# Two low parts of the value weights, made around the rotation instead of after it, in a kernel of two transformer blocks

## The chip, the cores and the metric

The kernel runs on one core of one Trainium2 chip. Its metric is the device time of one execution in microseconds (us). A core has five engines that run their own instruction streams: TensorE (PE; the loading of its weights is listed apart as PEld), VectorE (DVE), ScalarE (ACT), GpSimd (POOL) and SyncE (SP), which here only issues transfers. They wait for each other through semaphores.

## The reference, cut to what matters

Two blocks follow each other on 512 rows of 1024 numbers (and 16 learned rows ahead of them). The first block has two layers; in each, one large product gives a short convolution's inputs, and per head the queries, keys, values and gates of a retention:

```
proj = xn @ w_in[l] + b_in[l]
c_h, c_b, c_c, c_z, r_q, r_k, r_v, r_z, g_a, g_b = jnp.split(proj, split_at, axis=-1)
...
qf = _rope(q.astype(jnp.float32).reshape(Bsz, T, H, dk), pos)
kf = _rope(k.astype(jnp.float32).reshape(Bsz, T, H, dk), pos) * (dk ** -0.5)
...
s = jnp.einsum('bhnd,bhmd->bhnm', qi, ki) * intra_dec
intra = jnp.einsum('bhnm,bhmv->bhnv', s, vi)
...
return jnp.concatenate([x1 * cos - x2 * sin, x1 * sin + x2 * cos], axis=-1)   # _rope
```

There are 4 heads with 256 query and key columns and 512 value columns. The second block is a gated linear attention and a feed-forward layer that picks, for each row, 8 times 16 of 16384 experts and gathers their rows of `peer_u` and `peer_v` from memory.

## The kernel before, in words

The rows are worked in two halves of 256 (the first with the 16 learned rows, 272 in all). Each half goes through layer 0, layer 1 and the second block. So there are four passes over the heads, called here pass 0 and 1 (layers 0 and 1 of the first half) and pass 2 and 3 (the same of the second half). During passes 2 and 3 the first half's experts are worked beside the layers: GpSimd issues gathers, VectorE takes a dot product for each gathered row (line 1506, tile US), TensorE sums rows of `peer_v` (line 691). How many such pieces stand between two products is laid down when the program is built.

Weights come in pieces of 128x1024 numbers, called halves, numbered in the order of use, into one of 6 buffers RAW. ScalarE copies a half in a rounded type to WH, its high part (line 1033). VectorE takes RAW minus WH, rounded the same way, its low part, to WL (line 1471). WH and WL have 4 buffers each. A product is three matrix products: high by high, high by low, low by high (lines 614 to 616 where the weights are loaded into the array, lines 634 to 636 where they are streamed; "stationary" in the first case, the rows of the input in the second). SyncE loads RAW ahead and waits for the low part of the half whose buffer it fills.

In a head, TensorE's order is: four products of one half each for queries and keys (`mm_qk`); the previous head's result turned (`turn_rows`, line 735); for n = 0, 1 a block of values of two halves each (`product_rows`, 48 matrix products; in the first half of the rows a short product of the learned rows stands ahead of each, line 654); the previous head's output product (`out_rows`, four halves, tiles RH and RL); the scores (lines 764 and 772); the gate (four halves); scores by values (line 793). If the head's four query and key halves are H to H+3, the two blocks of values use H+4, H+5 and H+6, H+7.

VectorE follows in its own order, written by hand. Its helper makes low parts up to a number, and a product of one half asks for two halves ahead:

```
def splits(upto):
    while low[0] < min(upto, 2 * HALVES):
        ...
        dve.wait_ge(*sig("hi_done").at(j))
        e.tensor_tensor(WL[:, j % NSPLIT, :], RAW[:, j % NRAW, :], f32(WH[:, j % NSPLIT, :]),
                        ALU.subtract).then_inc(*sig("lo_done").by(j))
def take(n=1):
    half[0] += n
    splits(half[0] + 2)
```

So after the four query and key products the low parts up to H+5 are made. Then come `turn_rows` of the head before (line 1797 and 1805 write Z, ScalarE copies Z to RH, line 1810 makes RL), `rope` (the rotation, lines 1835 to 1843, which ends with `rot_done`), and `values`, whose first `take(2)` makes H+6 and H+7; then the bias is added to the first block (line 1861, tile VV), the next `take(2)` makes H+8 and H+9, and line 1861 follows for the second block. `product_rows` on TensorE waits for both low parts of its block. ScalarE makes the high part of H+6 at the last of the four query and key products, and that of H+7 after its copy to RH. The four banks of the product memory are used in turn, and a product waits until the user of its bank four products before has been read: the adds of line 1861 (VV) and, from the second head on, of line 1822 (YB) free banks so.

Of the kernel before, what the change touches and what calls it, by code (L numbers as in the profile page):

```python
# [330 lines left out]
def two_blocks(nc, d):  # L331
    with ExitStack() as ctx:
        signals, counts = {}, {}

        def sig(name, step=1):
            if name not in signals:
                shared = COUNTED_IN.get(name, name)
                if shared not in counts:
                    counts[shared] = Count(ctx.enter_context(nc.semaphore(shared)))
                signals[name] = Signal(name, counts[shared], step)  # L340
            return signals[name]

        def dma(name):
            return sig(name, 16)
# [181 lines left out]
        def f32(x):  # L526
            return x.bitcast(F32)

        def shape_of(p):

            g, l = divmod(p, DEPTH)
            return g, l, NM if p == 1 else 0, WA if g == 0 else 256, NM if g == 0 else 0
# [920 lines left out]
        def vector_program(dve):  # L1453
            e = dve.e
            follow, low, half = Follow(beats), [0], [0]
            step = sig("dve_step")

            def after_own():
                dve.wait_ge(*step.latest())

            def splits(upto):

                while low[0] < min(upto, 2 * HALVES):
                    j = low[0]
                    low[0] += 1
                    if j - HALVES in KEPT:
                        continue
                    if j - NSPLIT in KEPT:
                        dve.wait_ge(*dma(f"low_kept{j % NSPLIT}").at(j - NSPLIT))
# [8 lines that stand above are left out]
            def beat():  # L1478
                experts(follow.more())

            def product_T():
                take()
                beat()
# [304 lines left out]
            def turn_rows(p, h):  # L1788
                g, l, lo, W, xo = shape_of(p)
                dve.wait_ge(*sig("z_done").at(p, h, 3))  # L1790
                dve.wait_ge(*dma("gng_in").at(p))
                for jj in (0, 2):
                    i = banks.of(sig("zn_done"), p, h, jj + 1)
                    dve.wait_ge(*sig("mm_turn").at(p, h, jj))
                    for j in (jj, jj + 1):
                        c = 256 * (j % 2)
                        e.scalar_tensor_tensor(out=Z[:, j, xo:W], in0=PS[:, i, c:c + 256],
                                               scalar=GNG[:, 4 * h + j:4 * h + j + 1], in1=Z[:, j, xo:W],
                                               op0=ALU.mult, op1=ALU.mult).then_inc(*sig("zn_done").by(p, h, j))
                    beat()  # L1800
                if p == 0:
                    i = banks.of(sig("zm_done"), p, h)
                    dve.wait_ge(*sig("mm_turn").at(p, h, 4))
                    for j in range(4):
                        t = e.scalar_tensor_tensor(out=Z[:, j, 0:NM], in0=PS[:, i, NM * j:NM * j + NM],
                                                   scalar=GNG[:, 4 * h + j:4 * h + j + 1], in1=Z[:, j, 0:NM],
                                                   op0=ALU.mult, op1=ALU.mult)
                        t.then_inc(*(sig("zm_done").by(p, h) if j == 3 else step.by()))
                dve.wait_ge(*sig("rh_done").at(p, h))
                e.tensor_tensor(RL[:, :, lo:W], Z[:, :, lo:W], f32(RH[:, :, lo:W]), ALU.subtract).then_inc(  # L1810
                    *sig("rl_done").by(p, h))
# [13 lines left out]
            def rope(p, h):  # L1825
                g, l, lo, W, xo = shape_of(p)
                one, two = QK[:, 0:4:2, 0:W], QK[:, 1:4:2, 0:W]
                cos = CS[:, 0, 0:W].unsqueeze(1).broadcast_to([128, 2, W])
                sin = CS[:, 1, 0:W].unsqueeze(1).broadcast_to([128, 2, W])
                r_a, r_b, r_c = RP[:, 0, :, 0:W], RP[:, 1, :, 0:W], RP[:, 2, :, 0:W]  # L1830
                dve.wait_ge(*sig("qk_done").at(p, h, 3))
                dve.wait_ge(*dma("cs_in").at(p))
                if h > 0:
                    dve.wait_ge(*sig("mm_turn").at(p, h - 1, 4 if p == 0 else 2))
                e.tensor_tensor(r_a, one, cos, ALU.mult).then_inc(*step.by())
                e.tensor_tensor(r_b, two, sin, ALU.mult).then_inc(*step.by())
                e.tensor_tensor(r_c, one, sin, ALU.mult).then_inc(*step.by())
                after_own()
                e.tensor_tensor(one, r_a, r_b, ALU.subtract).then_inc(*step.by())
                after_own()  # L1840
                e.tensor_tensor(r_a, two, cos, ALU.mult).then_inc(*step.by())
                after_own()
                e.tensor_tensor(two, r_c, r_a, ALU.add).then_inc(*sig("rot_done").by(p, h))
# [44 lines left out]
            def heads(p):  # L1888
                g, l, lo, W, xo = shape_of(p)
                for h in range(5):  # L1890
                    if h < 4:
                        for n in range(4):
                            product_T()
                    if h > 0:
                        turn_rows(p, h - 1)
                    if h < 4:
                        rope(p, h)
                        values(p, h)
                    if h > 0:
                        out_rows(p, h - 1)  # L1900
                    if h == 4:
                        break
                    scores(p, h)
                    if g == 0:
                        dve.wait_ge(*sig("mm_vf").at(p, h))
                        e.tensor_tensor(VV[0:NM, 2, :], PS[0:NM, banks.of(sig("vm_done"), p, h), :], BV[0:NM, :],
                                        ALU.add).then_inc(*sig("vm_done").by(p, h))
                    for j in range(4):
                        product_T()
                    tiles = range(3 if p == 0 else 2)  # L1910
                    for b in tiles:
                        beat()
                    for b in tiles:
                        rows = NM if b == 2 else 128
                        dve.wait_ge(*sig("oo_done").at(p, h, b))
                        e.bn_stats(ST[0:rows, b, :], OO[0:rows, b, :]).then_inc(*step.by())
                        after_own()
                        if h > 0:
                            dve.wait_ge(*sig("on_done").at(p, h - 1, 2 if p == 0 else 1))
                        e.bn_aggr(MV[0:rows, b, :], ST[0:rows, b, :]).then_inc(*step.by())  # L1920
                        after_own()
                        e.tensor_copy(SS[0:rows, b:b + 1], MV[0:rows, b, 1:2]).then_inc(*step.by())
                    after_own()
                    e.tensor_scalar(SS[:, 0:3], SS[:, 0:3], 1.0, GN_EPS, ALU.mult, ALU.add).then_inc(
                        *sig("o_mean").by(p, h))
                    dve.wait_ge(*sig("o_root").at(p, h))
                    e.reciprocal(RS[:, 0:3], RS[:, 0:3]).then_inc(*step.by())
                    after_own()
                    for b in tiles:
                        rows = NM if b == 2 else 128  # L1930
                        e.scalar_tensor_tensor(out=MV[0:rows, b, 0:1], in0=MV[0:rows, b, 0:1], scalar=-1.0,
                                               in1=RS[0:rows, b:b + 1], op0=ALU.mult, op1=ALU.mult).then_inc(
                                                   *sig("o_bias").by(p, h, b))
# [229 lines left out]
            for g in range(2):  # L2163
                for l in range(DEPTH):
                    p = DEPTH * g + l
                    norm("L", p)
                    conv(p)
                    if p == 2:
                        experts(follow.more())
                    heads(p)  # L2170
                    merge(p)
                second(g)
# [569 lines left out]
```

## Time and profile before

| what | value |
|---|---|
| median of 3 runs | 3411.26 us (3405.49 to 3420.58) |
| the profiled execution | 3403.69 us, of which the span of its instructions is 3402.4 us |
| TensorE busy | 2573.2 us, 76% of the span |
| VectorE busy | 2133.5 us, 63% |
| ScalarE busy | 1092.1 us, 32% |
| GpSimd busy | 1180.1 us, 35% |

The profile is of one execution. An engine is busy while it executes; waits, branches and the issue of transfers are not counted. An idle time is put down to whoever ended it. In the strip of 40 slices (some 85 us each), the four passes over the heads lie in slices 3 to 5, 8 to 11, 17 to 20 and 23 to 27 (counted from 1); the last ten slices hold what is left of the experts.

### The profile page before, as it was taken

Reading aid. Unit: us, or ns where it says so; the run is one execution under the profiler, and the core shown is the slowest. Engines: PE = TensorE matmul, PEld = TensorE weight load, DVE = VectorE, ACT = ScalarE, POOL = GpSimd, SP = SyncE. Lnnn points to the kernel's source line nnn. Section 1 sums busy time; section 2 is a strip of 40 time slices with the busy share of each in tenths; the row PEclk is TensorE's granted clock in tenths of the full one; section 3 lists DMA queues with packets and bytes.
Section 4 is the critical chain, followed back from the end, with each engine's and each line's share of the span. In section 5 each row is a group of like instructions: output and inputs, shape, how many; then the busy total and the mean of one; then the engine's idle time right before and its main releaser. Section 6 shows DMA issues by size and latency. Waiting matters only on the chain.

```text
span 3402.4 us, 46776 instructions
## 1 busy us (share of the span) xinstructions
PE 2573.2 (76%) x18928; PEld 2147.2 (63%) x18928; DVE 2133.5 (63%) x3924; ACT 1092.1 (32%) x1606; POOL 1180.1 (35%) x1028
## 2 busy tenths in 40 slices
PE   7999889999888867999879999978987310232454
PEld 7988779988878767987779877666766000000000
DVE  5555566555557699998878776663447889455200
ACT  4444445443452333444354433334223000000000
POOL 0000000000000002466425565533621787777775
PEclk9999999999999988999889999989998655555678
DMA  5554345644543546898879999977965999999999
GB/s 182 180 176 153 119 162 169 198 156 160 168 143 109 191 151 224 331 358 324 303 270 383 390 370 355 349 284 282 404 255 210 369 337 402 358 410 409 409 383 362
DMA packets 262518, 931.28 MB, mean 274 GB/s; under 512 B 31968, under 2 KB 33664, under 8 KB 261792
## 3 DMA queue, kind: packets, MB, share of 16 engines
q0 software_dynamic: 147456, 536.94, 41.0%
q1 hardware_dynamic: 114848, 391.36, 33.8%
q8 instruction: 150, 2.46, 0.3%
q14 instruction: 64, 0.52, 0.0%
HBM read 906.02 MB, written 22.15 MB: 273 GB/s over the span
## 4 chain that ended last, share of the span: by engine, by line
PE 47%; DVE 18%; POOL 17%; issue 8%; DMA 7%; ACT 3%; SPq 0%; DVEq 0%; ACTq 0%
PE PS L614 10%; PE PS L615 9%; PE PS L616 9%; POOL US L2194 6%; POOL RAW L2183 4%; DVE WL L1471 4%; POOL US L2183 3%; DMA US<-in_peer_u,IDX 3%; PE PS L634 3%; PE PS L635 3%; PE PS L636 3%; DVE US L1506 3%; PE PS L793 3%; PE PS L691 2%; POOL VC L2194 2%
## 5 line engine op out<-in xcount | busy, mean ns | idle before, releaser
L2183 POOL DMA_INDIRECT US<-in_peer_u,IDX x360 | 474.3, 1318 | 1884.4 <-DVE IDX L1622 1391.0
L614 PE MATMUL PS<-XH,WH 128*128 128x256 f32 (+1 forms) x3136 | 910.7, 290 | 66.2 <-DVE WL L1471 38.3
L615 PE MATMUL PS<-XL,WH 128*128 128x256 f32 (+1 forms) x3136 | 901.7, 288 | 0.0
L616 PE MATMUL PS<-XH,WL 128*128 128x256 f32 (+1 forms) x3040 | 873.8, 287 | 0.0
L1471 DVE TENSOR_TENSOR WL<-RAW,WH 128x1024 fp32r<-128x1024 f32 x604 | 726.4, 1218 | 119.4 <-ACT WH L1033 118.0
L1033 ACT ACTIVATE WH<-RAW 128x1024 fp32r<-128x1024 f32 x616 | 640.5, 1051 | 414.8 <-PE PS L636 197.6
L614 PEld LDWEIGHTS PS<-XH,WH 128*128 128x128 f32 x3136 | 605.7, 193 | 111.3 <-issue 53.0
L615 PEld LDWEIGHTS PS<-XL,WH 128*128 128x128 f32 x3136 | 604.3, 193 | 0.0
L616 PEld LDWEIGHTS PS<-XH,WL 128*128 128x128 f32 x3040 | 587.6, 193 | 0.0
L2194 POOL DMA_INDIRECT US<-in_peer_v,IDXT x364 | 401.4, 1103 | 222.1 <-issue 102.0
L691 PE MATMUL PS<-US,BED 128*32 128x512 f32 x1456 | 226.3, 751 | 221.2 <-DMA US<-in_peer_v,IDXT 221.2
L1506 DVE CUSTOM_DVE_ANT_0 US<-US,HNA 128x1024 f32<-128x1024 f32 x256 | 307.9, 1216 | 59.0 <-DMA US<-in_peer_u,IDX 58.5
L691 PEld LDWEIGHTS PS<-US,BED 128*32 128x32 f32 x1456 | 45.2, 126 | 361.4 <-issue 200.5
L1506 DVE CUSTOM_DVE_ANT_0 RAW<-RAW,HNB 128x1024 f32<-128x1024 f32 x152 | 184.7, 1224 | 85.1 <-DMA RAW<-in_peer_u,IDX 81.0
L634 PE MATMUL PS<-WH,XH 128*128 128x256 f32 x640 | 192.1, 300 | 47.8 <-DVE WL L1471 47.8
L635 PE MATMUL PS<-WL,XH 128*128 128x256 f32 x640 | 188.2, 294 | 0.0
L636 PE MATMUL PS<-WH,XL 128*128 128x256 f32 x640 | 187.9, 294 | 0.0
L1506 DVE CUSTOM_DVE_ANT_0 US<-US,HNB 128x1024 f32<-128x1024 f32 x104 | 126.2, 1224 | 78.9 <-DMA US<-in_peer_u,IDX 76.3
L2183 POOL DMA_INDIRECT RAW<-in_peer_u,IDX x152 | 158.7, 1044 | 46.3 <-issue 46.3
L634 PEld LDWEIGHTS PS<-WH,XH 128*128 128x128 f32 x640 | 129.6, 203 | 60.5 <-issue 58.0
L614 PE MATMUL PS<-RH,WH 128*128 128x256 f32 (+1 forms) x512 | 150.1, 293 | 14.5 <-DVE RL L1810 14.5
L615 PE MATMUL PS<-RL,WH 128*128 128x256 f32 (+1 forms) x512 | 149.2, 291 | 0.0
(303 smaller groups left out, 4059.0 us busy)
## 6 DMA issues: line engine op xcount, KB each, us to landing
RAW<-in_halves SPq DMA_DIRECT2D x616, 512.0 KB, 4.5
low<-WL SPq DMA_DIRECT2D x12, 512.0 KB, 6.6
WLB<-low SPq DMA_DIRECT2D x12, 512.0 KB, 4.6
US<-in_peer_v,IDXT POOLq DMA_INDIRECT x364, 7.9
US<-in_peer_u,IDX POOLq DMA_INDIRECT x360, 7.9
rows<-HW SPq DMA_DIRECT2D x10, 512.0 KB, 2.9
HW<-in_x SPq DMA_DIRECT2D x8, 512.0 KB, 5.4
DT<-in_decay SPq DMA_DIRECT2D x16, 256.0 KB, 5.0
```

The source lines that it names most:

```text
L614: mm(PS[:, i, 0:hi - lo], wh[:, k, cols], xh[:, k, lo:hi], start=k == 0, stop=False)
L615: mm(PS[:, i, 0:hi - lo], wh[:, k, cols], xl[:, k, lo:hi], start=False, stop=False)
L616: t = mm(PS[:, i, 0:hi - lo], wl[:, k, cols], xh[:, k, lo:hi], start=False, stop=k == nk - 1)
L634: mm(o, xh[:, k, a:a + 128], wh[:, :, k, :], start=k == 0, stop=False)
L635: mm(o, xh[:, k, a:a + 128], wl[:, :, k, :], start=False, stop=False)
L636: t = mm(o, xl[:, k, a:a + 128], wh[:, :, k, :], start=False, stop=k == 7)
L691: t = mm(ACC[gb % 2][32 * c:32 * c + 32, 512 * h:512 * h + 512], weight_at(v, c), SETS[q][:, c, 512 * h:512 * h + 512], start=i == 0, stop ...
L1033: do(WH[:, j % NSPLIT, :], RAW[:, j % NRAW, :], ACT.Copy).then_inc(*sig("hi_done").by(j))
L1471: e.tensor_tensor(WL[:, j % NSPLIT, :], RAW[:, j % NRAW, :], f32(WH[:, j % NSPLIT, :]), ALU.subtract).then_inc(*sig("lo_done").by(j))
L1506: e.tensor_tensor_reduce(row_at(m), row_at(m), normed[gb // 2][:, gb % 2, :], 1.0, 0.0, ALU.mult, ALU.add, AC[:, gb % 2, n:n + 1]).then_in ...
L2183: go(out=row_at(m), out_offset=None, in_=d["peer_u_2"], in_offset=bass.IndirectOffsetOnAxis(ap=IDX[:, gb % 2, n:n + 1], axis=0)).then_inc( ...
L2194: go(out=SETS[q][:, c, :], out_offset=None, in_=d["peer_v_2"], in_offset=bass.IndirectOffsetOnAxis(ap=IDXT[:, gb % 2, t:t + 1], axis=0)).t ...
```

## The change

In `rope`, after the first three multiplications and ahead of the first wait for VectorE's own results, low parts are made up to `half[0] + 4`; in `heads`, after the four query and key products and ahead of the previous head's `turn_rows`, up to `half[0] + 3`. `half[0]` is H+4 at both places, so the first of the two (in the program's order) makes H+6 and the second H+7. `values` then finds both made and adds none.

```
--- before.py
+++ after.py
@@ -1835,6 +1835,7 @@
                 e.tensor_tensor(r_a, one, cos, ALU.mult).then_inc(*step.by())
                 e.tensor_tensor(r_b, two, sin, ALU.mult).then_inc(*step.by())
                 e.tensor_tensor(r_c, one, sin, ALU.mult).then_inc(*step.by())
+                splits(half[0] + 4)
                 after_own()
                 e.tensor_tensor(one, r_a, r_b, ALU.subtract).then_inc(*step.by())
                 after_own()
@@ -1891,6 +1892,8 @@
                     if h < 4:
                         for n in range(4):
                             product_T()
+                    if h < 4:
+                        splits(half[0] + 3)
                     if h > 0:
                         turn_rows(p, h - 1)
                     if h < 4:
```

On VectorE, in the third head of pass 0, the program had these rows from the last of the four query and key products to the lows of the output product (WL is the low part, Z and RL the previous head's result and its low part, RP and QK the rotation, VV the values):

```order
185 L1471 TENSOR_TENSOR WL<-RAW,WH 128x1024 x4
186 L1797 SCALAR_TENSOR_TENSOR Z<-PS,GNG,Z 128x256 x4
187 L1805 SCALAR_TENSOR_TENSOR Z<-PS,GNG,Z 128x16 x4
188 L1810 TENSOR_TENSOR RL<-Z,RH 128x1088
189 L1835 TENSOR_TENSOR RP<-QK,CS 128x544
190 L1836 TENSOR_TENSOR RP<-QK,CS 128x544
191 L1837 TENSOR_TENSOR RP<-QK,CS 128x544
192 L1839 TENSOR_TENSOR QK<-RP 128x2x272
193 L1841 TENSOR_TENSOR RP<-QK,CS 128x544
194 L1843 TENSOR_TENSOR QK<-RP 128x2x272
195 L1471 TENSOR_TENSOR WL<-RAW,WH 128x1024 x2
196 L1861 TENSOR_TENSOR VV<-PS,BV 128x2x256
```

In the changed program, at the same place (its lines from 1838 on are numbered one higher in `rope`):

```order
185 L1471 TENSOR_TENSOR WL<-RAW,WH 128x1024 x5
186 L1797 SCALAR_TENSOR_TENSOR Z<-PS,GNG,Z 128x256 x4
187 L1805 SCALAR_TENSOR_TENSOR Z<-PS,GNG,Z 128x16 x4
188 L1810 TENSOR_TENSOR RL<-Z,RH 128x1088
189 L1835 TENSOR_TENSOR RP<-QK,CS 128x544
190 L1836 TENSOR_TENSOR RP<-QK,CS 128x544
191 L1837 TENSOR_TENSOR RP<-QK,CS 128x544
192 L1471 TENSOR_TENSOR WL<-RAW,WH 128x1024
193 L1840 TENSOR_TENSOR QK<-RP 128x2x272
194 L1842 TENSOR_TENSOR RP<-QK,CS 128x544
195 L1844 TENSOR_TENSOR QK<-RP 128x2x272
196 L1862 TENSOR_TENSOR VV<-PS,BV 128x2x256
```

The pair of low parts in row 195 has gone: one is now the fifth of row 185, the other stands as row 192. On VectorE in the second head of pass 2, where dot products of gathered rows (US, with the readout AC) stand between the low parts, the program had:

```order
1192 L1506 ISA US,AC<-US,HNA 128x1024
1193 L1506 ISA AC 128x1
1194 L1797 SCALAR_TENSOR_TENSOR Z<-PS,GNG,Z 128x256 x4
1195 L1810 TENSOR_TENSOR RL<-Z,RH 128x4x256
1196 L1835 TENSOR_TENSOR RP<-QK,CS 128x2x256
1197 L1836 TENSOR_TENSOR RP<-QK,CS 128x2x256
1198 L1837 TENSOR_TENSOR RP<-QK,CS 128x2x256
1199 L1839 TENSOR_TENSOR QK<-RP 128x2x256
1200 L1841 TENSOR_TENSOR RP<-QK,CS 128x2x256
1201 L1843 TENSOR_TENSOR QK<-RP 128x2x256
1202 L1471 TENSOR_TENSOR WL<-RAW,WH 128x1024 x2
1203 L1506 ISA US,AC<-US,HNA 128x1024
```

In the changed program this place reads:

```order
1193 L1506 ISA US,AC<-US,HNA 128x1024
1194 L1506 ISA AC 128x1
1195 L1471 TENSOR_TENSOR WL<-RAW,WH 128x1024
1196 L1797 SCALAR_TENSOR_TENSOR Z<-PS,GNG,Z 128x256 x4
1197 L1810 TENSOR_TENSOR RL<-Z,RH 128x4x256
1198 L1835 TENSOR_TENSOR RP<-QK,CS 128x2x256
1199 L1836 TENSOR_TENSOR RP<-QK,CS 128x2x256
1200 L1837 TENSOR_TENSOR RP<-QK,CS 128x2x256
1201 L1471 TENSOR_TENSOR WL<-RAW,WH 128x1024
1202 L1840 TENSOR_TENSOR QK<-RP 128x2x256
1203 L1842 TENSOR_TENSOR RP<-QK,CS 128x2x256
1204 L1844 TENSOR_TENSOR QK<-RP 128x2x256
```

The number of low parts and of everything else is the same; the rows of TensorE, ScalarE, GpSimd and SyncE do not move.

## Rows read from the trace of the kernel before

**Rows 1.** The page: TensorE's busy tenths in 40 slices; chain that ended last.

```profile
PE   7999889999888867999879999978987310232454
...
PE 47%; DVE 18%; POOL 17%; issue 8%; DMA 7%; ACT 3%; SPq 0%; DVEq 0%; ACTq 0%
```

**Rows 2.** TensorE's waits, passes 0 to 3: us in total, times, longest.

```profile
PE PS L634 <- DVE WL L1471: 8.2, 3, 2.8
...
PE PS L634 <- DVE WL L1471: 7.1, 3, 2.4
...
PE PS L634 <- DVE WL L1471: 19.0, 4, 6.5
...
PE PS L634 <- DVE WL L1471: 13.6, 3, 6.3
```

**Rows 3.** Timeline of VectorE, third head of pass 0: start, length, [idle before].

```profile
294.95 1.66 DVE L1797 SCALAR_TENSOR_TENSOR Z<-PS,GNG,Z 128x256 f32<-128x256 f32 x4 [3.05 <-PE PS L735]
...
300.84 0.72 DVE L1837 TENSOR_TENSOR RP<-QK,CS 128x544 f32<-128x544 f32 x1
...
303.11 0.72 DVE L1843 TENSOR_TENSOR QK<-RP 128x544 f32<-128x544 f32 x1
303.75 2.35 DVE L1471 TENSOR_TENSOR WL<-RAW,WH 128x1024 fp32r<-128x1024 f32 x2
306.02 0.68 DVE L1861 TENSOR_TENSOR VV<-PS,BV 128x512 f32<-128x512 f32 x1
306.62 2.35 DVE L1471 TENSOR_TENSOR WL<-RAW,WH 128x1024 fp32r<-128x1024 f32 x2
```

**Rows 4.** Timeline of ScalarE, same head: the high parts of H+6 and H+7.

```profile
291.87 1.05 ACT L1033 ACTIVATE WH<-RAW 128x1024 fp32r<-128x1024 f32 x1
...
298.23 1.04 ACT L1033 ACTIVATE WH<-RAW 128x1024 fp32r<-128x1024 f32 x1
```

**Rows 5.** Timeline of TensorE, same head: around the second block of values.

```profile
303.15 0.40 PE L654 MATMUL PS<-RAW,XM 128*32 128x256 f32 x4
306.25 0.55 PE L634 MATMUL PS<-WH,XH 128*128 128x256 f32 x1 [2.70 <-DVE WL L1471]
```

**Rows 6.** Stretches of second blocks: us, busy of five engines, clock, DMA share, GB/s.

```profile
242.90:248.70 5.80, 5.79 (x49) 5.80 (x50) 2.74 (x3) 0.00 (x0) 0.00 (x0) 1.00 0.88 282
306.20:313.50 7.30, 7.25 (x48) 7.28 (x49) 2.77 (x3) 0.00 (x0) 0.00 (x0) 0.77 0.83 284
...
842.20:849.40 7.20, 7.20 (x48) 7.20 (x49) 2.71 (x3) 0.00 (x0) 0.00 (x0) 0.77 0.78 283
```

**Rows 7.** Timeline of VectorE, second head of pass 2.

```profile
1487.20 1.66 DVE L1797 SCALAR_TENSOR_TENSOR Z<-PS,GNG,Z 128x256 f32<-128x256 f32 x4
...
1493.05 0.69 DVE L1839 TENSOR_TENSOR QK<-RP 128x512 f32<-128x512 f32 x1
...
1495.11 2.35 DVE L1471 TENSOR_TENSOR WL<-RAW,WH 128x1024 fp32r<-128x1024 f32 x2
...
1507.12 0.68 DVE L1861 TENSOR_TENSOR VV<-PS,BV 128x512 f32<-128x512 f32 x1
```

**Rows 8.** Timelines of pass 2: TensorE, first two heads; VectorE and TensorE, third.

```profile
1453.94 0.39 PE L614 MATMUL PS<-XH,WH 128*128 128x256 f32 x1 [0.53 <-DVE VV L1861]
...
1509.11 0.28 PE L614 MATMUL PS<-RH,WH 128*128 128x256 f32 x1
...
1586.50 0.74 DVE L1822 TENSOR_TENSOR YB<-PS,YB 128x256 f32<-128x256 f32 x2
...
1587.16 0.39 PE L772 MATMUL PS<-QK,KP 128*16 128x256 f32 x1
```

**Rows 9.** Pass 3: the stretch as in rows 6; VectorE's longest wait.

```profile
1920.00:2215.00 295.00, 268.09 (x1888) 220.65 (x1880) 204.81 (x329) 104.71 (x138) 164.59 (x127) 0.95 0.97 361
...
DVE US L1506 <- DMA US<-in_peer_u,IDX: 43.2, 9, 11.9
```

**Rows 10.** ScalarE's waits in passes 2 and 3 for weights that are loaded.

```profile
ACT WH L1033 <- DMA RAW<-in_halves: 22.8, 8, 9.2
```

More of the change, by code:

```diff
@@ L1837, in rope @@
                 e.tensor_tensor(r_c, one, sin, ALU.mult).then_inc(*step.by())
+                splits(half[0] + 4)
                 after_own()
@@ L1893, in heads @@
                             product_T()
+                    if h < 4:
+                        splits(half[0] + 3)
                     if h > 0:
```

## The prediction

> **What bounds the kernel now.** I read the page first, then TensorE's waits pass by pass, then the timelines of three engines around one such wait, then the clock and the transfers. In the chain that ended last TensorE has 47% and VectorE 18%, and in the strip of 40 slices TensorE is busy eight or nine tenths through nearly all of the first 26 [rows 1]: up to there a microsecond that TensorE need not wait is a microsecond of the kernel, unless something else is late next. What it waits for in the passes over the heads is above all one thing, the low parts of a block of values: 8.2, 7.1, 19.0 and 13.6 us in passes 0 to 3 [rows 2], together 47.9 us in 13 waits, 1.4% of the time.
>
> The third head of pass 0 shows how one comes about. TensorE ends the short product ahead of the second block at 303.15 + 0.40 = 303.55, and starts the block at 306.25, after 2.70 us of idle time that a low part ended [rows 5]. VectorE meanwhile rotates until 303.11 + 0.72 = 303.83 and makes the block's two low parts in 2.35 us, until 306.10 [rows 3]. TensorE starts 0.15 us later, which is what such a release costs.
>
> **The first low part (H+6), moved ahead of the turned rows.** Its high part is there at 291.87 + 1.05 = 292.92 [rows 4]. VectorE is idle for 3.05 us until TensorE's turned rows let it start at 294.95 [rows 3]. One low part takes about 1.2 us (2.35 for two), so it runs from 292.9 to 294.1, inside that idle time, and costs nothing. Where the cover is gone it pushes the turned rows, the copy to RH, RL and the rotation back by 1.2 us: in the second head of pass 2 VectorE comes to the turned rows at 1487.20 with no idle time ahead [rows 7].
>
> **The second (H+7), moved into the rotation.** Its high part is there at 298.23 + 1.04 = 299.27 [rows 4], the third multiplication ends at 300.84 + 0.72 = 301.56 [rows 3], so the low part is done at about 302.75 and released at 302.9, before TensorE asks for it at 303.55. The wait of 2.70 us goes entirely.
>
> **What is late next in passes 0 and 1.** The rest of the rotation ends 1.2 us later, at 305.0. The scores need it only after the second block and the output product; in a first head, which has no output product, 5.8 us of second block [rows 6] still cover it. The values' bias then follows at 305.0 instead of 306.02, the next two low parts are done at about 308.0 instead of 308.97 [rows 3], and TensorE, at 303.6 + 5.8 = 309.4 behind its block, finds them ready. SyncE's store of the keys and the two loads behind it wait for the end of the rotation or for these low parts; the end at 305.0 stands against 304.97 and 306.10, the ends of the two low parts before, so the queue loses nothing. I take the full 8.2 + 7.1 = **15.3 us**.
>
> **The clock.** The 48 matrix products of a second block take 5.8 us at a granted clock of 1.00 in the second head of pass 0, and 7.3 us at a mean of 0.77 in the third; 7.2 us at 0.77 in the last head of pass 1 [rows 6]. So part of a slowed block ran at the lower level, 1.2 instead of 2.4 GHz, right after a wait (2.70 us in the third head [rows 5]); the second head's block, after a wait as long (three make 8.2 [rows 2]), did not fall. Third and fourth heads of both passes read like the two shown: four times about 1.45 us, **5.8 us**. With no wait ahead I expect the block at the full level. The bounds are 0 (it falls anyway, since turned rows and short products stand ahead) and 5.8; I take 5.8, as each slowed block began right behind a wait.
>
> **Pass 2.** Here VectorE has work without a pause. The first low part only changes places, but TensorE need no longer wait for the last three operations of the rotation: from 1493.05 to 1495.11 [rows 7], 2.1 us in each head. VectorE's later work comes no earlier, though, so TensorE gains only up to its next mark. In the first head the product at 1453.94 already waits 0.53 us for VV [rows 8]: gain 0. In the second, VV is read at 1507.12 + 0.68 = 1507.80 [rows 7], which frees the bank of the product that started at 1509.11 [rows 8]: 1.3 less the release, 1.15. In the third, the first of two YB adds from 1586.50, each about 0.41, frees at 1586.91 the bank of the score product that starts at 1587.16 [rows 8]: 0.1. The fourth I put between these, at 1.0. Together **2.2 us**, with bounds of 0 and 4 x 2.1 = 8.4.
>
> **Pass 3.** The transfers are the limit: a share of 0.97 at 361 GB/s, and VectorE waits 43.2 us for gathered rows, in nine waits [rows 9], three times TensorE's 13.6. Its dot products stand between the low parts and the statistics of the head, so what TensorE gains at a block it mostly waits again. Bounds: 0, and 3 x (2.1 + 1.2 where the first low part is covered) + 3 x 1.5 of clock = 14.4. I take **3 us**, near the lower end.
>
> The Trainium skill says in "Perfetto Trace Analysis", section "Roofline", that a lone core can draw more than its share of 358 GB/s, up to its 16 DMA engines' 435 GB/s in sum. By that, 361 GB/s would leave a sixth of room, gathers asked for earlier would land earlier, and pass 3 would give its 14.4 us, for a kernel at 3374. The trace does not agree that there is room: at 361 GB/s its engines read as busy for 0.97 of the stretch.
>
> **The sum.** 15.3 + 5.8 + 2.2 + 3.0 = 26.3 us. The profiled execution took 3403.7 us (span 3402.4 and 1.3 around it), so 3377.4; the median of the three runs is 7.6 above it, so I forecast **3385 us**, 0.8% less. All that follows pass 3 starts earlier by the sum and is otherwise the same. A change under 0.5%, 17 us, is about what a measurement here cannot tell from none.
>
> **Rivals.** *The second half gives its share too.* For it: 32.6 of the 47.9 us lie there [rows 2], and if gathers are only as late as they are asked for, they come earlier with TensorE. The page named above would have pass 3 go this way. Against it: the marks of pass 2 and the share of 0.97. 15.3 + 5.8 + 8.4 + 14.4 = 43.9 us, 3367. Chance 0.13.
>
> *The wait goes, but is partly given back in passes 0 and 1*: the clock falls all the same, or the output product meets VectorE. For it: two of six waits went without a slow block, so wait and clock are not tied one to one. Against it: 309.4 against 308.0 above. 15.3 + 2.2 without the clock is 3394; with a third of the waits back too, some 3400. Chance 0.17.
>
> *Slower.* The first low part needs ScalarE's high part, and that needs the loaded weights. In passes 2 and 3 ScalarE waits for loads 8 times, 22.8 us, once 9.2 [rows 10]. Where that load is the one of H+6, VectorE now stands still ahead of the turned rows, with rotation and dot products behind it and GpSimd's gathers behind these; before, all that was done first. At 9.2 us a hold, three holds eat the 26.3; with six, 55 - 26 = 29 us slower, 3440. Against it: the 8 waits average 2.9 us, and the turned rows start behind four products. Chance 0.04.
>
> That the change leaves the wait where it is would need another cause than the low parts; the 0.15 us between 306.10 and 306.25 excludes that nearly (0.01).
>
> **How the numbers follow.** The forecast has 0.65. Of this some 0.57 lies beyond 17 us and 0.08 within, as the runs differ by 15 us among themselves. The first rival adds 0.13 to faster, the second 0.07 to faster and 0.10 to same, the third 0.04 to slower, the last 0.01 to same: 0.77, 0.19, 0.04. The range goes from 3364, the first rival less a little of the runs' spread, to 3400, the second's far end; outside lie about 2 in 10.
>
> **What would show it.** Right: no wait for a low part at line 634 in heads 2 to 4 of passes 0 and 1; blocks of 5.8 us at 1.00 there; pass 2's waits shorter by some 2.1 us each, and the score product of its third head as close behind the YB add as now. Wrong: blocks still at 0.77; new waits for RL, VV or a low part ahead of the output product; a wait of VectorE for ScalarE ahead of the turned rows; waits for gathered rows in pass 3 that shrink.

## The result, and the profile after

The changed kernel takes a median of 3377.27 us (3370.98 to 3380.62, 4 runs), against 3412.16 us (3405.49 to 3420.58, 4 runs) of the kernel before beside it: a ratio of 0.99, with a 95% interval of 0.9881 to 0.992. The forecast was 3385 us, 3364 to 3400. The profiled execution took 3370.98 us, 3369.7 of it span, 32.7 us less than before.

From the page of the changed kernel: busy time, TensorE's strip, and the chain that ended last.

```profile
PE 2563.0 (76%) x18928; PEld 2140.4 (64%) x18928; DVE 2133.2 (63%) x3924; ACT 1092.1 (32%) x1606; POOL 1182.0 (35%) x1028
...
PE   7999889999888867999879999878987310232444
...
PE 45%; POOL 18%; DVE 18%; issue 8%; DMA 7%; ACT 3%; SPq 0%; DVEq 0%; ACTq 0%
```

The engines' work is what it was (busy times in the table of the profile before, strip and chain in [rows 1]): VectorE's busy time moves by 0.3 us. TensorE's falls by 10 us with the same number of matrix products, so some of these are quicker; the stretches below show that it is the clock. The other 22.5 us of the span are idle time of TensorE that has gone.

TensorE's waits in the changed kernel, passes 0 to 3 (us in total, times, longest):

```profile
PE PS L735 <- ACT OO L1249: 5.0, 1, 5.0
PE PS L614 <- DVE RL L1810: 3.5, 1, 3.5
PE PS L654 <- DVE YL L1949: 2.9, 1, 2.9
...
PE PS L634 <- DVE WL L1471: 11.1, 3, 4.4
...
PE PS L614 <- DVE VV L1862: 1.9, 1, 1.9
PE PS L614 <- DVE YB L1822: 1.8, 3, 1.0
PE PS L772 <- DVE YB L1822: 0.8, 1, 0.8
...
PE PS L735 <- ACT OO L1249: 7.4, 1, 7.4
PE PS L634 <- DVE WL L1471: 4.7, 3, 3.3
PE PS L614 <- DVE WL L1471: 3.5, 2, 1.9
PE PS L614 <- DVE VV L1862: 3.4, 1, 3.4
PE PS L614 <- DVE RL L1810: 3.3, 1, 3.3
PE PS L614 <- ACT WH L1033: 1.5, 1, 1.5
```

The first three rows are all that is left in and just behind pass 0: none is a low part at line 634, and all three stood there before with the same lengths. Pass 1 has no low part at line 634 either, so the 8.2 and 7.1 us of [rows 2] are gone without a new wait in their place. In pass 2 the 19.0 us are 11.1 (the three long waits are 2.2 us shorter each, and the short one in the first head is gone), but 1.9 for VV and 2.6 for YB stand beside them. The last six rows are all of pass 3: its 13.6 have become 4.7, but other waits there are longer than they were. Before, they read:

```profile
PE PS L735 <- ACT OO L1249: 5.0, 1, 5.0
PE PS L614 <- DVE VV L1861: 4.7, 1, 4.7
PE PS L614 <- DVE RL L1810: 3.3, 1, 3.3
PE PS L614 <- DVE WL L1471: 1.0, 2, 0.6
```

So of the 8.9 us that went at line 634 in pass 3, some 5 came back: TensorE's waits in the pass add up to 27.6 us before and 23.8 after.

The third head of pass 0 on VectorE (start, length, [idle before]), which answers to [rows 3]:

```profile
289.18 1.23 DVE L1471 TENSOR_TENSOR WL<-RAW,WH 128x1024 fp32r<-128x1024 f32 x1 [1.06 <-ACT WH L1033]
291.18 1.66 DVE L1797 SCALAR_TENSOR_TENSOR Z<-PS,GNG,Z 128x256 f32<-128x256 f32 x4 [0.77 <-PE PS L735]
...
297.07 0.72 DVE L1837 TENSOR_TENSOR RP<-QK,CS 128x544 f32<-128x544 f32 x1
297.70 1.22 DVE L1471 TENSOR_TENSOR WL<-RAW,WH 128x1024 fp32r<-128x1024 f32 x1
298.84 0.72 DVE L1840 TENSOR_TENSOR QK<-RP 128x544 f32<-128x544 f32 x1
...
300.35 0.73 DVE L1844 TENSOR_TENSOR QK<-RP 128x544 f32<-128x544 f32 x1
```

The idle time of 3.05 us ahead of the turned rows is now 1.06 of waiting for the high part, 1.23 of low part and 0.77 of waiting for TensorE: 3.06. The first low part lies in it whole and costs nothing. The second ends at 298.92, inside the rotation.

The same place on TensorE, which answers to [rows 5]:

```profile
298.71 1.07 PE L654 MATMUL PS<-RAW,XM 128*32 128x256 f32 x16
299.71 0.39 PE L634 MATMUL PS<-WH,XH 128*128 128x256 f32 x1
```

The second block follows the short product at once, 0.8 us after its last low part.

Stretches of the changed kernel: second blocks in heads 2 and 3 of pass 0 and 4 of pass 1, as [rows 6], then all of pass 3 (us, busy of five engines, clock, DMA share, GB/s):

```profile
239.00:245.00 6.00, 6.00 (x53) 5.91 (x50) 4.33 (x6) 1.53 (x3) 0.00 (x0) 1.00 0.62 182
299.70:305.70 6.00, 6.00 (x54) 5.99 (x51) 4.21 (x5) 1.45 (x3) 0.00 (x0) 1.00 0.63 205
...
821.50:827.50 6.00, 6.00 (x54) 5.95 (x51) 3.88 (x5) 1.49 (x3) 0.00 (x0) 1.00 0.68 216
1905.30:2204.70 299.40, 275.67 (x1947) 227.04 (x1946) 211.28 (x342) 107.21 (x140) 168.89 (x126) 0.94 0.95 357
```

All three blocks run at a granted 1.00, which is 2.4 GHz, where two of the three shown before had a mean of 0.77.

To see where the time went I cut each trace at the first query and key product of a pass, at the first gate product behind the last head, and at the start of the last feed-forward product (line 614; behind it lies the tail with the rest of the experts). These are my own sums of starts on TensorE, in us, as lengths before and after; "between" is all the rest ahead of the tail.

| | pass 0 | pass 1 | pass 2 | pass 3 | between | tail |
|---|---|---|---|---|---|---|
| before | 266.35 | 251.87 | 275.25 | 305.29 | 1509.25 | 794.39 |
| after | 254.76 | 242.71 | 271.69 | 299.35 | 1513.15 | 788.00 |
| difference | -11.59 | -9.16 | -3.56 | -5.94 | +3.90 | -6.39 |

### The profile page after: what moved, and what is told of

The parts are those of the page before. It is cut to its first block, busy times and chain, and to the rows that moved or that the text cites. A ratio compares the mean times of both kernels' runs of the same rounds, so it can differ in the third digit from the quotient of the medians.

```text
span 3369.7 us, 46776 instructions
## 1 busy us (share of the span) xinstructions
PE 2563.0 (76%) x18928; PEld 2140.4 (64%) x18928; DVE 2133.2 (63%) x3924; ACT 1092.1 (32%) x1606; POOL 1182.0 (35%) x1028
## 4 chain that ended last, share of the span: by engine, by line
PE 45%; POOL 18%; DVE 18%; issue 8%; DMA 7%; ACT 3%; SPq 0%; DVEq 0%; ACTq 0%
PE PS L614 10%; PE PS L616 9%; PE PS L615 9%; POOL US L2197 7%; POOL RAW L2186 4%; DVE WL L1471 4%; DMA US<-in_peer_u,IDX 4%; POOL US L2186 4%; DVE US L1506 3%; PE PS L634 3%; PE PS L635 3%; PE PS L636 3%; PE PS L793 3%; POOL VC L2197 2%; PE PS L691 2%
## 5 line engine op out<-in xcount | busy, mean ns | idle before, releaser
L2197 POOL DMA_INDIRECT US<-in_peer_v,IDXT x364 | 411.0, 1129 | 221.7 <-issue 104.3
L616 PE MATMUL PS<-RH,WL 128*128 128x256 f32 (+1 forms) x512 | 149.3, 292 | 0.0
```

The source lines that it names most:

```text
L616: t = mm(PS[:, i, 0:hi - lo], wl[:, k, cols], xh[:, k, lo:hi], start=False, stop=k == nk - 1)
L2197: go(out=SETS[q][:, c, :], out_offset=None, in_=d["peer_v_2"], in_offset=bass.IndirectOffsetOnAxis(ap=IDXT[:, gb % 2, t:t + 1], axis=0)).t ...
```

## The experiments

My theory was the prediction's: the low parts' wait and the clock behind it give the gain in passes 0 and 1; VectorE's own marks cap pass 2; the gathers cap pass 3. The rivals were that the clock does not hang on the wait, and that something else holds the second half. Differences of passes below are against the kernel before, cut as above, unless a line says otherwise.

**Each of the two added lines alone.** The first kernel has only the line ahead of the turned rows: H+6 is made there, H+7 behind the rotation as before. The second has only the line in the rotation, which then makes both low parts there.

```diff
-                splits(half[0] + 4)        # first kernel, in rope
-                    if h < 4:              # second kernel, in heads
-                        splits(half[0] + 3)
```

> Only the low part H+6 is made ahead of the turned rows; H+7 stays behind the rotation. Theory (TensorE starts a second block when its second low part is done, so each low part and each operation ahead of it counts): the six waits of passes 0 and 1 shrink by one low part, 1.2 us each, from 2.3 to 2.8 to some 1.1 to 1.6, 7 us in sum; in passes 2 and 3 the block's wait does not shrink where VectorE is never idle (0 in pass 2, up to 1.2 a head in pass 3). If the clock falls only behind a wait of about 2.3 us and more, the four slowed blocks are fast as well: 13 us less than before in passes 0 and 1, about 15 in the whole. Rival (the wait is for one of the two alone, or the fall of the clock comes with the turned rows and not with the wait): no wait shrinks or the slow blocks stay at 7.3 us, 7 us or less in the whole.

> Both low parts are made within the rotation, behind its third multiplication; nothing ahead of the turned rows. Theory: in passes 0 and 1 the second low part ends at 303.9 instead of 302.75 (in the time of the third head of pass 0), so a wait of 0.2 to 0.5 us is left of 2.7, and no slow block: 12.5 + 5.8, some 18 us less than before; in pass 2 the wait shrinks by the three operations of the rotation, 2.1 us, as with the whole change, so the second half gains about what the whole change gains there (pass 2: 3.6, pass 3: up to 5.9). Whole: 22 to 27 us less than before. Rival (the place ahead of the turned rows is what matters, as VectorE is idle there): less than half of the gain of the whole change, 15 us or less.

First line alone: 3394.37 us, ratio 0.9955 (0.9939 to 0.9971); passes -6.7, -5.6, -0.1, -3.7. Second line alone: 3387.57 us, 0.9943 (0.9921 to 0.9965); passes -10.7, -9.8, -3.5, -4.8. With the first alone TensorE still waits in six heads, but less long. Its waits in passes 0 and 1 of that kernel:

```profile
PE PS L634 <- DVE WL L1471: 4.8, 3, 1.6
...
PE PS L634 <- DVE WL L1471: 3.7, 3, 1.3
```

Stretches of three of the blocks behind these waits, in the same kernel:

```profile
241.20:247.10 5.90, 5.90 (x50) 5.90 (x51) 2.71 (x3) 0.00 (x0) 0.00 (x0) 1.00 0.99 334
303.40:309.30 5.90, 5.89 (x50) 5.90 (x50) 2.73 (x3) 0.00 (x0) 0.00 (x0) 1.00 1.00 349
830.70:836.60 5.90, 5.90 (x50) 5.90 (x51) 2.71 (x3) 0.17 (x1) 0.00 (x0) 1.00 0.90 339
```

15.3 - 8.5 = 6.8 us of wait went, and the passes gave 12.3: the other 5.5 are the clock, which stays at 1.00 in the three stretches shown; all six blocks, behind waits of 1.2 to 1.65 us, take 5.92 or 5.93 us. The two gains don't add up (17 and 24 us against 35 for both), since either line alone brings the clock back. The one in the rotation gives more, since it puts both low parts ahead of three operations; 0.05 to 0.5 us of wait are left in these heads, which the line ahead of the turned rows takes away.

**The change in passes 0 and 1 alone, and in 2 and 3 alone.**

```diff
+                if p < 2:                  # the other kernel: p > 1
                     splits(half[0] + 4)
...
-                    if h < 4:
+                    if h < 4 and p < 2:
                         splits(half[0] + 3)
```

> The whole change, but in passes 0 and 1 alone. Theory: 15.3 us of waits and 5.8 us of slow blocks, 21 us less than before; the passes 2 and 3 and the rest as before but earlier. The blocks of passes 0 and 1 read 5.9 us at a clock of 1.00. Rival (the second half gives its share): the gain here is the smaller part, 15 us or less, since what is won ahead of the second half is waited for again there.

> The whole change, but in passes 2 and 3 alone. Theory: 2 to 4 us in pass 2, where VectorE has no idle time, and 3 to 6 us in pass 3; the tail behind starts so much earlier: 5 to 10 us less than before, on the edge of what can be told. Rival (the waits of the second half, 32.6 us, go as those of the first): 17 us or more. With the run of passes 0 and 1 alone the two gains should add up to that of the whole change, 32 to 35 us; what is missing is a gain that needs both.

3392.05 us, 0.9953 (0.9935 to 0.9972), and 3402.95 us, 0.9975 (0.996 to 0.9991): 19.5 and 8.6 us, together 28.1, where I had expected the sum to be 32 to 35. The whole change's 34.9 is not clear of 28.1, as the intervals are wide. The traces are sharper: in the first kernel, passes 0 and 1 gave 12.4 and 10.1 and the others nothing; in the second, passes 2 and 3 gave 3.6 and 6.6 and the others nothing. Each pass gains by its own lines, and some seven tenths of the gain lie where VectorE has idle time.

**Pass 2's marks taken away.** If VV and YB are what TensorE runs into, then making these adds ahead of the dot product that stands there must give more. `beat()` puts in the next piece of expert work, here a dot product:

```diff
                     if j % 2 == 0:
                         take()
-                    beat()
                     if h > 0:
                         ...
                                         YB[:, j, lo:W], ALU.add).then_inc(*sig("yo_added").by(p, h, j))
+                    beat()
...
                     take(2)
                     beat()
-                    beat()
                     dve.wait_ge(*sig("mm_v").at(p, h, n))
                     ...
                                         *sig("vv_done").by(p, h, n))
+                    beat()
```

A second kernel has, besides, the low part ahead of the rotation's first multiplication instead of behind the third, where it comes 1.8 us earlier.

```diff
+                splits(half[0] + 4)
                 e.tensor_tensor(r_a, one, cos, ALU.mult).then_inc(*step.by())
                 ...
-                splits(half[0] + 4)
```

> The whole change, and VectorE's adds that free TensorE's banks stand ahead of the dot products of their place: the YB add ahead of its beat in the output product, the VV add between the two beats of its block. Same work. Theory (marks): TensorE's waits for YB and VV in pass 2 go, and pass 2 gives back 2 to 4 us more than with the whole change, 268 to 270 us instead of 271.7; pass 3 0 to 3 us. Rival (gathers or something else holds TensorE there): pass 2 stays at 271 to 272.

> The adds ahead of the dot products, as in the run of the adds alone, and H+7 ahead of the rotation's first multiplication instead of behind its third. Theory (marks): with the marks earlier, the shorter wait of the block now counts: pass 2 takes 264 to 268 us, less than with either edit alone. Rival: no shorter than with the adds alone. If VectorE's sheer work bounds the pass, both stay near 270.

TensorE's waits in pass 2 of the first of the two:

```profile
PE PS L634 <- DVE WL L1471: 11.2, 3, 4.4
...
PE PS L614 <- DVE VV L1861: 1.4, 1, 1.4
PE PS L764 <- DVE YB L1821: 0.5, 1, 0.5
PE PS L614 <- DVE YB L1821: 0.2, 1, 0.2
```

The same of the second:

```profile
PE PS L614 <- DVE WL L1471: 6.5, 2, 3.2
PE PS L634 <- DVE WL L1471: 5.7, 3, 2.6
```

The first kernel does what it should: waits for VV and YB fall from 4.5 to 2.1 us and pass 2 takes 269.2 instead of 271.7. The second misses: its pass 2 takes 272.2, where 264 to 268 was expected. The wait at line 634 halves, but 6.5 us for low parts of the output product (line 614) stand in its place. The low part is earlier and what stands behind it later; VectorE's idle time in the pass stays at 30.0 us (29.8 with the change, by my sums). In pass 3 the first kernel misses too: up to 3 us less was expected, and it takes 3.2 us more than the change. That is a little more than the pass varies between profiles of one kernel (2.8 us, below), and VectorE waits 61.2 us for gathered rows there, against 48.3 to 50.9 in the three profiles of the change; that the later dot products cause it is not shown. As a whole they take 3378.8 us, 0.99 (0.9881 to 0.9919), and 3378.43 us, 0.991 (0.989 to 0.993): no better than the change.

**Pass 3 with half the gathered bytes.** Both kernels gather 512 of the 1024 numbers of a row, of `peer_u` (shown) and of `peer_v`; the dot product is made in two pieces of 512, and the row sums read the same half twice, so the experts' values are not those of the reference. One is without the change, one with it.

```diff
-                go(out=row_at(m), out_offset=None, in_=d["peer_u_2"],
+                go(out=row_at(m)[:, 0:512], out_offset=None, in_=d["peer_u_2"].rearrange("r (two c) -> (r two) c", two=2),
```

> The kernel before with half of the gathered bytes: each gather brings 512 numbers instead of 1024, and each dot product is made of two halves of 512 over the same numbers, each row sum reads the first 512 twice; the experts' values are so not those of the reference. It is the base for the next run. In pass 3 VectorE's waits for gathered rows (43.2 us) should all but go, the share of the transfers fall from 0.97 to some 0.6; dot products some 0.2 to 0.4 us longer each.

> The whole change with the same halved gathers. Theory (in pass 3 late gathers eat what TensorE gains at its blocks): pass 3 is 9 to 13 us shorter than in the halved kernel without the change, against 5.9 us with whole gathers. Rival (VectorE's order eats it there as in pass 2): 6 us or less. Pass 2, whose transfers are less pressed, gains 3 to 5 us in both.

The stretch of pass 3 without the change, in the columns used above:

```profile
1938.70:2231.40 292.70, 273.06 (x1947) 224.96 (x1946) 222.57 (x480) 107.21 (x140) 148.93 (x126) 0.95 0.75 248
```

The same with it:

```profile
1913.20:2191.70 278.50, 267.72 (x1946) 219.63 (x1945) 221.45 (x480) 107.24 (x140) 151.58 (x126) 0.98 0.78 261
```

VectorE's waits for gathered rows and TensorE's for low parts in that stretch, without the change:

```profile
DVE US L1511 <- DMA US<-in_peer_u,IDX: 11.6, 3, 6.1
...
PE PS L634 <- DVE WL L1471: 11.9, 3, 4.5
```

And with it:

```profile
DVE US L1511 <- DMA US<-in_peer_u,IDX: 12.8, 4, 5.9
...
PE PS L634 <- DVE WL L1471: 3.0, 3, 1.5
```

3376.45 and 3339.94 us, one run each. The halving took less off the transfers than expected: their share is 0.75, not some 0.6, and 11.6 of 43.2 us of VectorE's waits for gathered rows are left. Pass 3 goes from 292.7 to 278.6: 14.15 us, more than the 9 to 13 expected, and almost the 14.4 that the prediction had as its bound. With whole rows the same change gives 5.9.

TensorE's own times say where the difference lies. The low parts' waits at line 634 fall by 8.9 us in both cases. With half the bytes no other wait grows (all of them add up to 19.6 us, then 10.7), and TensorE's busy time falls by 5.3 us, as the granted clock of the stretch goes from 0.95 to 0.98. With whole rows some 5 us of waits come back elsewhere, and busy time falls by 2.1 us only. So it is the gathered bytes that eat the rest. In pass 2 the change gives only 1.9 us here, instead of the 3 to 5 expected. VectorE has more to do there than with whole rows (595 instructions in that stretch against 396, as each dot product is made in two pieces); whether that is the reason was not tested.

**Is the tail tied to the change?** In the first pair it was 6.4 us shorter, though nothing in it was changed. Two more profiles of each kernel:

> The kernel before once more, for the length of its stages. In the profiles so far the head passes are the same within 0.5 us, but the stretch behind the last product, with 560 gathers and 299.1 MB left in every one, takes 788 to 801 us. Theory (that stretch differs from run to run and not by the change): here it lies in the same band, 788 to 802, and so does that of the change; the stretch ahead of it takes 2608 +- 2 us, as in the first profile, and the gain shown by the profiles is 26 to 28 us ahead of it. Rival (the change shortens the stretch behind too, which would explain that the medians differ by 33 to 35 us): without the change 800 or more in every profile, with it under 796.

> The whole change once more, for the same question. Theory: 2581 +- 2 us ahead of the end of the last product, behind it 788 to 802. Rival: behind it under 796 in every profile of the change.

> The kernel before a third time, for the length of its stages. Theory: 2608 +- 2 us ahead of the last product's start, 788 to 802 behind it. Rival: 800 or more behind it.

> The whole change a third time, for the length of its stages. Theory: 2581 +- 2 us ahead of the last product's start, 788 to 802 behind it. Rival: under 796 behind it.

Without: 3409.16 and 3402.53 us; with: 3385.99 and 3380.64 us. Means of three profiles each, the first pair included:

| | pass 0 | pass 1 | pass 2 | pass 3 | between | all ahead of the tail | tail |
|---|---|---|---|---|---|---|---|
| without | 266.49 | 251.94 | 275.25 | 304.04 | 1512.04 | 2609.76 | 794.1 (790.7 to 797.2) |
| with | 254.82 | 242.49 | 271.73 | 298.34 | 1515.49 | 2582.87 | 795.0 (788.0 to 799.2) |
| difference | -11.67 | -9.45 | -3.52 | -5.70 | +3.45 | -26.89 | +0.9 |

The tail is not tied to the change. Ahead of it three of the four lie outside what I had expected, two at 2610.6 and 2610.7 instead of 2608 ± 2 and one at 2585.5 instead of 2581 ± 2; the mean difference is 26.9, within the 26 to 28 expected.

## Why the prediction was right, and where its terms were off

**Passes 0 and 1 (predicted 21.1, measured 21.1 over three pairs).** Both terms hold: the 15.3 us of waits went without a new one, and the two low parts lie where they were put, the first in idle time, the second in the rotation. The clock's term holds in kind. In five profiles without the change in these passes, 22 of 30 such blocks took 7.25 to 7.46 us behind waits of 2.33 to 2.78 us, and eight took 5.92 or 5.93; with both lines 42 of 42 took 5.96 (seven profiles). The second rival, a clock that falls anyway, is refuted, by these and by the first low part alone.

That the sum agrees to the tenth is luck. By my sums of blocks the clock gave 6.3 us over the three pairs (5.7 to 7.4), as it depends on which blocks happen to fall. Some 0.7 went back at a place that the prediction did not look at: the output product of a pass's last head, 96 matrix products behind a wait of 3.3 to 3.5 us for RL, starts slow in every kernel; in pass 1 it took 13.1 to 13.3 us before and 13.4 to 14.2 after, at a mean granted clock of 0.87 and 0.80 in the first pair. Three other kernels with both lines in these passes (the change in passes 0 and 1 alone, and the two with VectorE's adds moved) show 13.2 us there, and gained 22.5 us.

**Pass 2 (predicted 2.2, measured 3.5).** The mechanism held: 7.9 us of wait at line 634 went and 4.0 came back at the marks that were named (VV from 0.5 to 1.9, YB from nothing to 2.6). In the third head the score product stands as close behind the YB add as was said. Three products of pass 2 in TensorE's timeline, changed kernel:

```profile
1434.01 0.39 PE L614 MATMUL PS<-XH,WH 128*128 128x256 f32 x1 [1.92 <-DVE VV L1862]
...
1555.47 0.39 PE L614 MATMUL PS<-RH,WH 128*128 128x256 f32 x1 [0.63 <-DVE YB L1822]
1565.62 1.04 PE L772 MATMUL PS<-QK,KP 128*16 128x256 f32 x4 [0.85 <-DVE YB L1822]
```

And the YB add ahead of the last of them, in VectorE's:

```profile
1565.15 0.74 DVE L1822 TENSOR_TENSOR YB<-PS,YB 128x256 f32<-128x256 f32 x2
```

In the first head the wait for VV grew by the 1.4 us by which the block came earlier: gain nothing, as predicted. The step that failed is "VectorE's later work comes no earlier, though, so TensorE gains only up to its next mark". The YB add at 1565.15 stands 159.93 us behind the start of its pass, and that at 1586.50 of [rows 8] stood 161.56 behind: 1.6 us earlier. VectorE is idle for 32.4 us of this pass before and 29.8 after, by my sums (mostly behind TensorE's and ScalarE's results), and what TensorE does earlier ends some of that. The marks moved along, so the term was too small, by 1.3. That these marks are what is left of the cap is shown in part: with the adds ahead of the dot products pass 2 gave 2.5 us more, but the attempt to gain still more failed.

**Pass 3 (predicted 3.0, measured 5.7).** Also mis-sized: I put the value near the lower end because the gathers limit, and it lies a little under the middle of 0 to 14.4. "What TensorE gains at a block it mostly waits again" holds: of 8.9 us some 5 were waited again. The 3.8 us left are near the 3 that I put down; what that leaves out is the quicker matrix products, 2.1 us of busy time in the first pair and 2.5 over three, as the stretch's granted clock goes from a mean of 0.94 to 0.96. That the gathers limit is shown: with half their bytes the bound is all but reached. VectorE's waits in pass 3 of the changed kernel, with whole rows:

```profile
DVE US L1506 <- DMA US<-in_peer_u,IDX: 48.3, 12, 11.9
...
DVE WL L1471 <- ACT WH L1033: 2.2, 4, 1.3
```

And ScalarE's for loaded weights, from pass 2 through pass 3:

```profile
ACT WH L1033 <- DMA RAW<-in_halves: 12.8, 5, 9.4
```

The waits for gathered rows did not shrink but grew from 43.2 us [rows 9] to 48.3 (41.2 to 43.2 in the three profiles without the change, 48.3 to 50.9 in the three with it): part of what TensorE gained, VectorE waited again. The Trainium skill's rule on room above 358 GB/s ("Perfetto Trace Analysis", "Roofline") would, as the prediction read it, have had them land earlier. The trace does not agree at whole rows, where pass 3 moved 351 GB/s before and 357 after, both at a DMA share of 0.95; the gain came in full only when the stretch needed 261 GB/s at 0.78. The ceiling itself is not refuted: the page of the changed kernel has slices at 400 to 409 GB/s. What pass 3's mix of gathers and weight loads lacks to get there stays open.

**Slower.** ScalarE still waited 9.4 us for one load, but VectorE's waits for high parts come to 2.2 us in pass 3, the longest 1.3, and in pass 2 to 2.9, the longest 2.3: none of the long waits was that of H+6 in the turned rows' way.

**The sum.** 26.3 was predicted and 26.9 measured ahead of the tail, closer than the terms deserve: passes 2 and 3 gave 4.0 more than I put down, and 3.4 came back outside the passes, where the prediction had "otherwise the same" (+0.6, +1.0 and +0.9 between the passes, +1.7 behind pass 3, -0.8 ahead of pass 0). Most of this is no larger than the profiles' own spread: "between" differs by up to 4.8 us among three profiles of one kernel. The +1.0 between passes 1 and 2 shows in all three pairs, but not in the three other kernels with both lines in passes 0 and 1, which take 522.0 to 522.2 us there like the kernel before (521.9 to 522.1); its cause stays open.

One slip in the prediction's arithmetic changed nothing: the second rival's 15.3 + 2.2 leaves out the 3.0 of pass 3, with which it comes to 3391 and not 3394.

**What stays open.** The medians differ by 34.9 us (27 to 41 by the interval), the three pairs of profiles by 26.9 ahead of the tail. The three profiled executions of before (mean 3405.1) lie 7 under its median, those of the change (mean 3379.2) 2 above. I took the 7.6 us between the profiled run and the median as common to both kernels; in these executions it was not, and that is most of what lies between 3385 and 3377. With three profiled executions each, and executions of one kernel 10 to 15 us apart, it may be chance. An execution without a profile has no trace, so I can't say where those 8 us lie.

## What to carry to other kernels

An engine that works strictly in its written order makes others wait for an operation by where that stands, not by how long it takes: look in its timeline for idle time, or for work nobody waits for yet, ahead of the operation that somebody does wait for, and put it there. Price the move against the next mark on the same engine: where it has slack the whole wait comes back, with the clock behind it, and where it is full or fed by saturated transfers only part of it (here 3.5 of at most 8.4 us, and 5.7 of at most 14.4). Halving the suspected limit (here the gathered bytes) with and without the change says in two runs what it eats.

## What the runs showed of the hardware

Waits as short as 2.3 to 2.8 us between matrix products can cost more than themselves. In passes 0 and 1, where a short product of the learned rows stands just ahead of the wait, part of the next 48 products ran at the lower level in 22 of 30 cases, at a mean clock of 0.77 in the stretches shown, for about 1.5 us more. Waits up to 1.65 us in the same place cost no clock in six of six.

Passes 2 and 3 have no such short product, and over all the profiles their second blocks that waited fall into three groups, by my sums of starts: behind waits of up to 1.85 us none of 12 was slow, behind 1.95 to 3.23 us three of 10, and behind 3.30 to 7.12 us all 57. So no short product is needed (the three slow ones of the middle group stood behind 2.30, 2.41 and 2.73 us), and in the middle group the length of the wait does not decide: a block behind 3.23 us ran at a granted 1.00, one behind 2.41 us at a mean of 0.78.

Which blocks fall changes from run to run of the same instructions: the second block in the second head of pass 0, always behind a wait of 2.78 us, took 5.92 or 5.93 us in three profiles, and 7.46 and 7.43 in two others.

The Trainium skill says in "TensorE: Matmul & The Clock Gate", Part 1, that the chip's watch over activity runs freely, so that the same kernel meets it at a different phase each time. The trace agrees so far as that one place fell in two of five profiles; the phase itself is in no trace here.
